# The running maximum of the decay matrix as three bf16 parts on 96 partitions, with one bf16 product for each head

## The chip, the cores and the metric

The kernel runs on the 8 cores of one Trainium2 chip. All cores run the same program on their own share of the data, and no core waits for another. The metric is the device time in microseconds (us) of the slowest core. TensorE (PE in the profile) multiplies matrices into the 8 PSUM banks, VectorE (DVE) and ScalarE (ACT) work elementwise, GpSimd (POOL) and SyncE (SP) start transfers.

## What is computed

The reference is one layer of a decoder: a half-step SwiGLU FFN, a mixer, a second half-step FFN, for 4 prompts of 4096 tokens and 128 single-token samples. The mixer has four mLSTM heads and a sliding-window attention. The change touches the mLSTM alone, which goes through a prompt in chunks of 128 tokens:

```python
bcum = jnp.cumsum(fj, axis=1)
log_inter = bcum + m[:, None, :]
log_intra = bcum[:, :, None, :] - bcum[:, None, :, :] + ij[:, None, :, :]
log_intra = jnp.where(causal, log_intra, -jnp.inf)
m_t = jnp.maximum(log_inter, jnp.max(log_intra, axis=2))
w_inter = jnp.exp(log_inter - m_t)
scores = jnp.einsum('bthd,bshd->btsh', qj, kj) * jnp.exp(log_intra - m_t[:, :, None, :])
```

With B = bcum, a = i - B and G the running maximum of a (and of the carried maximum), m_t is B + G, and the exponent of the decay matrix is a[s] - G[t]: B drops out. So the kernel needs, for each head, G[t] laid along the free axis and repeated on all 128 partitions.

## The kernel before

**Work of a core.** Two cores share a prompt. Each runs 7 passes of the FFN, over 8, 8, 6, 5, 5, 5 and 6 tiles of 128 rows (first FFN, a mixed pair of passes, second FFN), and 32 mixer chunks. Chunks 0 to 10 (`c < FULL`) only carry the state on; chunks 11 to 31 are computed in full, and those 21 alone build a decay matrix. The mixer work of the core's 16 sample rows lies in the same stage as chunks 0 to 10. In an FFN pass, PE forms a gate product (`g`, L987) and an up product (`u`, L994) for each of 22 weight blocks and two column tiles, ACT and DVE turn these into the activation, and the down products (`dn`, L1004) follow group by group.

**What sets the order.** Nothing is scheduled at run time. `plan()` lists every step with its engine, a duration (a table of numbers written by hand), the steps that must come first, and a rank; `Plan.run` steps through time and puts on each free engine, for PE the able step of lowest rank, for the others the one that became able first. On PE a mixer step of chunk c has rank 1 + c/100 and an FFN step rank 8 or 9: the mixer goes first when it can, and the FFN fills. An FFN step may hold 4 of the 8 banks, a mixer step the other 4. The result is a fixed order for each engine, which the engines then run at their own pace, held by semaphores. So a changed number in the table can change the order of everything behind it.

**The steps that the change touches**, for a full chunk c:

- `gate` (PE, L1024) projects the two gates to 4 rows each; ACT forms log-sigmoid in `gts[:, 0, :]`; DVE (L1693 to L1707) scans B, forms a, scans the maximum G into `gts[:, 3, :]` and copies what is carried. `gts` is 32-bit, on 4 partitions, one for each head.
- `scal` (PE, L1054 to L1058) transposes these rows, DVE (`scal`, L1724 to L1732) takes the columns, ACT (`scal2`, L1402) the exponentials, then come `scal2`, `vw` and the state update `upd`.
- `D` (PE, L1072, L1073) repeats G over all partitions: for each head a product of `sel(hd)`, a column of the 32-bit identity repeated 128 times (4 x 128), with `gts[:, 3, :]` (4 x 128), and then one bf16 product that adds 1e30 above the diagonal. ACT takes exp(a - G) to `DT`, DVE multiplies it into the scores (`S`), and `num`, `sm`, the norm (`rms1`, `rms2`), `ybm`, `yT` and the output projection `wo` (L1186) follow.
- The names of the attention steps are `qa`, `ka`, `sc`, `P`, `PT`, `pv`. Of these `sc` is the longest on DVE (a mask, a maximum and three small steps, L1604, L1867, L1869).

The `gate` of chunk c waits on DVE for `D` of chunk c - 1, since it overwrites G.

Of the kernel before, what the change touches and what calls it, by code (L numbers as in the profile page):

```python
# [7 lines left out]
BF16 = mybir.dt.bfloat16  # L8
I32 = mybir.dt.int32
AF = mybir.ActivationFunctionType  # L10
ALU = mybir.AluOpType
AX = mybir.AxisListType

D = 1024
# [67 lines left out]
FULL, XFIRST, XLAST = 11, 22, 32  # L82
# [178 lines left out]
def plan():  # L261
# [56 lines left out]
    def mixer(c):  # L318
        full = c >= FULL
        behind = ('SP', ('xl', 15)) if 2 <= c < 8 else ('SP', ('xl', 21)) if c == 10 else None  # L320
        r = 1 + c / 100
        pe, act, dve = (lambda *n: ('PE', n)), (lambda *n: ('ACT', n)), (lambda *n: ('DVE', n))
        has = lambda f: f if c else None
        was = lambda f: f if c > FULL else None
        m = lambda e, name, us, *first, **kw: put(e, (name, c), us, *first, rank=r, **kw)
# [10 lines left out]
        m('PE', 'hT', 0.55, dve('hn', c), reader='ACT')  # L336
        m('ACT', 'hT', 1.05, pe('hT', c), *[has(pe(n, c - 1)) for n in ('gate', 'k', 'v')], *[was(pe(n, c - 1)) for n in ('o', 'q', 'ka', 'qa')])
        m('PE', 'gate', 0.55, act('hT', c), has(pe('scal', c - 1)), was(pe('D', c - 1)), reader='DVE')
        m('ACT', 'gate', 0.65, pe('gate', c), has(dve('gate', c - 1)), c == FULL and dve('rebase'))
        m('DVE', 'gate', 2.6, act('gate', c), c == FULL and ('SP', ('bi',)))  # L340
        m('PE', 'k', 1.75, act('hT', c), has(pe('upd', c - 1)), was(pe('sm', c - 1)), was(pe('kT', c - 1)), reader='ACT')
        m('ACT', 'k', 0.65, pe('k', c))
# [13 lines left out]
        if full:  # L356
            m('PE', 'q', 2.0, act('hT', c), *[was(pe(n, c - 1)) for n in ('S', 'qC', 'sm')], reader='ACT')
            m('ACT', 'q', 0.65, pe('q', c), c == FULL and act('fold', 15))
            m('PE', 'kT', 0.35, act('k', c), was(pe('S', c - 1)), reader='ACT')
            m('ACT', 'kT', 0.6, pe('kT', c), c == FULL and act('fold', 15))  # L360
            m('PE', 'D', 1.4, dve('gate', c), dve('scal', c), was(dve('S', c - 1)), was(dve('rms1', c - 1)), reader='ACT')
            m('ACT', 'D', 1.6, pe('D', c), c == FULL and act('fold', 15))
            m('PE', 'qa', 1.75, act('hT', c), was(pe('qaT', c - 1)), was(act('qa2', c - 1)), reader='DVE')
            m('ACT', 'qa', 1.25, pe('qa', c), c == FULL and act('fold', 15))
            m('DVE', 'qa', 0.75, act('qa', c))
            m('ACT', 'qa2', 0.65, dve('qa', c), *[was(dve('sc', c - 1, hp)) for hp in range(4)], *[was(act('P', c - 1, hp)) for hp in range(4)])
            m('PE', 'qaT', 0.35, act('qa', c), *[was(pe('sc', c - 1, hp)) for hp in range(4)], reader='ACT')
            m('ACT', 'qaT', 0.6, pe('qaT', c))
            m('PE', 'S', 0.35, act('kT', c), act('q', c), act('D', c), was(pe('num', c - 1)), was(pe('sm', c - 1)), reader='DVE')
            m('DVE', 'S', 0.75, pe('S', c), act('D', c))  # L370
            m('PE', 'qC', 0.35, act('q', c), act('upd', c - 1), act('scal2', c), was(dve('ybm', c - 1)), reader='DVE')
            m('DVE', 'qC', 0.75, pe('qC', c), act('scal2', c))
            m('PE', 'num', 0.35, dve('S', c), dve('v', c), dve('qC', c), reader='DVE')
            m('DVE', 'num', 0.75, pe('num', c), dve('qC', c))
            m('PE', 'sm', 0.5, dve('S', c), dve('scal2', c), act('q', c), act('k', c), was(dve('sm', c - 1)), dve('upd', FULL - 1), was(dve('rms2', c - 1)), reader='DVE')
            m('DVE', 'sm', 1.6, pe('sm', c))
# [152 lines left out]
def write_program(counted, PLAN):  # L529
# [9 lines left out]
    def sb(name, shape, dt=F32):  # L539
        return es.enter_context(nc.sbuf_tensor("sb_" + name, list(shape), dt))  # L540
# [50 lines left out]
    nmc = sb("nmc", [128, 8]); gonc = sb("gonc", [128, 4])  # L591
    gkb = sb("gkb", [128, 64]); gkq = sb("gkq", [128, 64])
    sel = lambda hd: identf[0:4, hd:hd + 1].to_broadcast([4, 128])
    scal = sb("scal", [128, 160])
    mu_p = scal[:, 0:4]; nT = scal[:, 4:8]; den = scal[:, 8:12]; t4a = scal[:, 12:16]; t4b = scal[:, 16:20]; ssh = scal[:, 20:24]
    comb = scal[:, 24:28]; car = scal[0:4, 28:32]; car2 = scal[0:4, 32:36]
# [348 lines left out]
    def _(e):  # L945
# [20 lines left out]
        for it in P.orders['PE']:  # L966
# [100 lines left out]
            elif k == 'D':  # L1067
                c = it[1]
                take(b, act, 'D', c)
                e.wait_ge(*dve.at('G', c))  # L1070
                for hd in range(4):
                    e.matmul(ps[:, hd * 128:(hd + 1) * 128], sel(hd), gts[:, 3, :], start=hd == 0, stop=False)  # L1072
                m = e.matmul(ps[:, :], identb[:, :], maskb[:, :].unsqueeze(1).to_broadcast([128, 4, 128]), start=False, stop=True)  # L1073
                m.then_inc(*pe.up('D', c))
            elif k == 'kaT':
# [220 lines left out]
    def _(e):  # L1296
# [4 lines left out]
        for it in P.orders['ACT']:  # L1301
# [78 lines left out]
            elif k == 'gate':  # L1380
# [2 lines left out]
                e.wait_ge(*pe.at('gate', c))  # L1383
                if c:
                    e.wait_ge(*dve.at('G', c - 1))
                e.activation(ee, ps[0:4, 0:128], AF.Exp, bias=car[:, 2:3], scale=-1.0).then_inc(*act.up())
                own()
                e.activation(ee, ee, AF.Ln, bias=1.0).then_inc(*act.up('sp', c))
# [210 lines left out]
    def _(e):  # L1599
        def own():  # L1600
            e.wait_ge(*dve.now())

        def tt(*a):
            return e.tensor_tensor(*a)  # L1604
# [8 lines left out]
        for it in P.orders['DVE']:  # L1613
# [40 lines left out]
            elif k == 'mixbeg':  # L1654
# [8 lines left out]
                e.memset(vA3.rearrange("p c h d -> p (c h d)"), 1.0)  # L1663
                e.memset(kaT3[2], 0.0)
                e.memset(gts[:, 0, :], 0.0)
                e.tensor_scalar(nsnk, snkb, -1.0, None, ALU.mult)
                e.tensor_scalar(car[:, 2:3], car[:, 2:3], -1.0, None, ALU.mult)
                tt(car[:, 3:4], car[:, 3:4], amask[0:4, 0:1], ALU.add)
# [15 lines left out]
            elif k == 'gate':  # L1684
# [20 lines left out]
                e.tensor_scalar(dg, identf[0:4, 0:4], G_[:, 127:128], None, ALU.mult)  # L1705
                e.tensor_copy(car[:, 0:1], B_[:, 127:128])
                e.tensor_copy(car[:, 1:2], G_[:, 127:128]).then_inc(*dve.up('G', c))  # L1707
            elif k == 'v':
                c = it[1]
                e.wait_ge(*pe.at('v', c))  # L1710
# [493 lines left out]
```

## Time and profile before

| | us |
|---|---|
| median of 3 runs | 1957.59 |
| lowest and highest of them | 1956.55, 1963.69 |
| the profiled execution, its own time | 1958.87 |
| its span, first to last instruction, slowest core (3) | 1957.3 |
| spans of the other cores | 1944.8 to 1952.7 |
| PE busy | 1855.2 (95%) |
| DVE busy | 1285.0 (66%) |
| ACT busy | 1058.0 (54%) |

Busy time is the union of an engine's instructions. The profile is one execution, read on core 3. Three stages matter here: up to about 285 us there is only FFN, from there to about 680 us the chunks without a decay matrix and the samples go along with it, and from 680 to 1740 us the 21 full chunks do.

### The profile page before, as it was taken

To read this page: it belongs to the slowest core of one execution; us is meant where nothing else is said; L and a number is where in the kernel's file an instruction comes from. 1 tells how busy PE (TensorE), PEld (TensorE's weight loads), DVE (VectorE), ACT (ScalarE), POOL (GpSimd) and SP (SyncE) were. 2 spreads that over 40 slices of the span, in tenths; PEclk is the share of its full clock that TensorE was granted. 3 is DMA by queue.
4 is the path that set the end of the run, shared out by engine and by line. 5 is a ranking of instruction groups with operands and counts; after the bars stand their busy time and mean duration, and the time that the engine had idled before them with its cause. 6 is when DMAs were issued, how large, how long until landed. Compare 5 with 4: busy or idle time off the path is not lost.

```text
span 1957.3 us, 44830 instructions; the slowest of 8 cores (1944.8 to 1957.3 us)
## 1 busy us (share of the span) xinstructions
PE 1855.2 (95%) x12829; PEld 1077.9 (55%) x12829; DVE 1285.0 (66%) x3238; ACT 1058.0 (54%) x2328; POOL 172.5 (9%) x270
## 2 busy tenths in 40 slices
PE   4999998998999999999999999999999999999998
PEld 3556554443345565655665655665655565555554
DVE  4442357877975777785687776677765777755444
ACT  5531146432246675765766766766755676564333
POOL 1001000000000100101110101100001000011110
PEclk9999999998998999999999999999999999999999
DMA  9855485355478653535543636642558254376554
GB/s 225 217 120 92 71 206 110 87 98 109 102 159 216 173 109 88 139 67 138 123 97 67 120 67 152 129 89 64 109 108 192 47 130 92 79 149 135 81 93 119
DMA packets 90642, 233.35 MB, mean 119 GB/s; under 512 B 8660, under 2 KB 30472, under 8 KB 89192
## 3 DMA queue, kind: packets, MB, share of 16 engines
q0 software_dynamic: 48048, 137.56, 40.1%
q1 hardware_dynamic: 42360, 92.93, 14.2%
q8 instruction: 116, 1.90, 0.4%
q14 instruction: 118, 0.97, 0.2%
HBM read 313.41 MB, written 45.65 MB: 183 GB/s over the span
## 4 chain that ended last, share of the span: by engine, by line
PE 74%; DVE 13%; issue 5%; ACT 4%; DMA 3%; DVEq 1%; ACTq 0%; SPq 0%; POOL 0%; POOLq 0%
PE ps L1004 19%; PE ps L987 17%; PE ps L994 16%; PE ps L956 8%; PE ps L1186 3%; PE ps L962 2%; DVE sb_xr L1653 1%; DVE sb_sg L1604 1%; DVE sb_scal L1604 1%; DVE sb_actb L1604 1%; DVE sb_scal L1867 1%; DVE ps L1604 1%; PE ps L1072 1%; DMA sb_xm<-y,sb_rowt 1%; DVE sb_mix L1604 1%
## 5 line engine op out<-in xcount | busy, mean ns | idle before, releaser
L987 PE MATMUL ps<-sb_hT,sb_ring 128*128 128x320 bf16 (+5 forms) x2640 | 472.9, 322 | 20.0 <-DVE sb_sg L1604 11.9
L994 PE MATMUL ps<-sb_hT,sb_ring 128*128 128x320 bf16 (+5 forms) x2640 | 472.6, 322 | 14.0 <-DVE sb_actb L1604 6.6
L1004 PE MATMUL ps<-sb_ring,sb_actb 128*128 128x512 bf16 (+1 forms) x1980 | 452.3, 380 | 12.5 <-DVE sb_actb L1604 9.7
L987 PEld LDWEIGHTS ps<-sb_hT,sb_ring 128*128 128x128 bf16 x2640 | 252.4, 98 | 177.9 <-issue 32.3
L994 PEld LDWEIGHTS ps<-sb_hT,sb_ring 128*128 128x128 bf16 x2640 | 252.2, 98 | 169.1 <-issue 24.9
L1338 ACT ACTIVATE sb_sg<-ps 128x320 f32<-128x320 f32 (+5 forms) x276 | 132.6, 480 | 336.4 <-PE ps L987 235.2
L1004 PEld LDWEIGHTS ps<-sb_ring,sb_actb 128*128 128x128 bf16 (+1 forms) x1980 | 186.2, 98 | 230.3 <-issue 24.3
L1653 DVE SCALAR_TENSOR_TENSOR sb_xr<-ps,sb_xr 128x512 f32<-128x512 f32 x344 | 231.1, 686 | 91.7 <-PE ps L1004 87.8
L1604 DVE TENSOR_TENSOR sb_actb<-sb_sg,ps 128x320 bf16<-128x320 f32 (+4 forms) x330 | 177.1, 537 | 136.1 <-PE ps L994 99.6
L1604 DVE TENSOR_TENSOR sb_sg<-sb_sg,ps 128x320 f32<-128x320 f32 (+5 forms) x276 | 148.3, 538 | 139.1 <-ACT sb_sg L1342 136.0
L956 PE MATMUL ps<-sb_win,sb_mix 128*128 128x512 bf16 (+1 forms) x1024 | 220.4, 361 | 2.3 <-DVE sb_mix L1604 0.8
L1340 ACT ACTIVATE sb_sg<-sb_sg 128x320 f32<-128x320 f32 (+5 forms) x276 | 141.9, 514 | 26.2 <-ACT sb_sg L1338 1.1
L1342 ACT ACTIVATE sb_sg<-sb_sg 128x320 f32<-128x320 f32 (+5 forms) x276 | 141.9, 514 | 25.9 <-ACT sb_sg L1340 0.7
L956 PEld LDWEIGHTS ps<-sb_win,sb_mix 128*128 128x128 bf16 x1024 | 95.4, 98 | 94.9 <-issue 5.5
L900 POOL DMA_DIRECT2D sb_ring<-wgu x110 | 60.1, 550 | 855.9 <-PE ps L994 403.1
L1336 ACT ACTIVATE sb_sg<-ps 128x352 f32<-128x352 f32 (+1 forms) x54 | 24.8, 459 | 120.4 <-PE ps L987 119.6
L1519 ACT ACTIVATE sb_mix<-ps,sb_scal 128x256 bf16<-128x256 f32 x168 | 84.2, 551 | 0.0
L1186 PE MATMUL ps<-sb_wout,sb_mix 128*128 128x512 bf16 x336 | 76.4, 379 | 0.4 <-ACT sb_mix L1529 0.4
L1526 ACT ACTIVATE sb_mix<-ps 128x512 bf16<-128x512 bf16 x84 | 49.7, 592 | 41.2 <-PE ps L1160 40.9
L1624 DVE SCALAR_TENSOR_TENSOR sb_hn<-sb_xr,sb_statF,sb_gain 128x1024 bf16<-128x1024 f32 x43 | 55.0, 1280 | 18.8 <-ACT sb_statF L1322 18.6
L1604 DVE TENSOR_TENSOR sb_scal<-sb_scal 128x2 f32<-128x2 f32 (+2 forms) x296 | 46.0, 161 | 30.9 <-ACT sb_scal L1508 1.7
L1604 DVE TENSOR_TENSOR ps<-ps,sb_swamb 128x512 f32<-128x512 f32 x84 | 58.3, 694 | 11.7 <-PE ps L1152 4.2
(280 smaller groups left out, 2057.8 us busy)
## 6 DMA issues: line engine op xcount, KB each, us to landing
sb_ring<-wgu POOLq DMA_DIRECT2D x110, 512.0 KB, 6.9
sb_ring<-wd POOLq DMA_DIRECT2D x55, 512.0 KB, 7.0
sb_ring<-wgux POOLq DMA_DIRECT2D x44, 512.0 KB, 6.2
y<-sb_xr SPq DMA_DIRECT2D x43, 512.0 KB, 5.1
sb_mix<-win SPq DMA_DIRECT2D x8, 1426.0 KB, 14.7
sb_xr<-xin SPq DMA_DIRECT2D x22, 512.0 KB, 14.5
sb_ring<-wdx POOLq DMA_DIRECT2D x22, 512.0 KB, 7.3
x<-sb_xm SPq DMA_DIRECT2D x14, 512.0 KB, 2.7
```

The costliest lines, as they stand in the source:

```text
L900: e.dma_start(out=ring[:, n % RING, :], in_=by_pass(p, wgu1_d, wgux_d, wgu2_d)[j]).then_inc(d_w[n % RING].sem, 16)
L956: m = e.matmul(psb[bk][:, 0:n], hTr[:, dc, :], winv[:, dc, c0:c0 + n], start=dc == 0, stop=dc == 7)
L987: m = e.matmul(ps[:, 0:w], wgu(p, j)[:, 0, dc, :], hTv(p)[:, dc, t0:t0 + w], start=dc == 0, stop=dc == 7)
L994: m = e.matmul(ps[:, 0:w], wgu(p, j)[:, 1, dc, :], hTv(p)[:, dc, t0:t0 + w], start=dc == 0, stop=dc == 7)
L1004: m = e.matmul(ps[0:nt, :], actv[:, jl, i * 128:i * 128 + nt], wd(p, gi, jl)[:, half * 512:(half + 1) * 512], start=jl == 0, stop=jl == nj ...
L1186: m = e.matmul(ps[:, :], yTt[:, fc, :], woutv[:, fc, half * 512:(half + 1) * 512], start=fc == 0, stop=fc == 7)
L1338: e.activation(sg[:, s2, 0:w], ps[:, 0:w], AF.Exp, scale=-1.0).then_inc(*act.up())
L1340: e.activation(sg[:, s2, 0:w], sg[:, s2, 0:w], AF.Ln, bias=1.0).then_inc(*act.up())
L1342: e.activation(sg[:, s2, 0:w], sg[:, s2, 0:w], AF.Exp, scale=-1.0).then_inc(*act.up('sg', p, j, t_))
L1519: a = e.activation(Pb[:, g_, :], pb[:, g_ * 256:(g_ + 1) * 256], AF.Exp, bias=negm[:, hd:hd + 1], scale=rq[:, hd:hd + 1])
L1604: return e.tensor_tensor(*a)
L1653: e.scalar_tensor_tensor(xh, ps[0:rows(p, i), :], 0.5, xh, ALU.mult, ALU.add).then_inc(*dve.up('acc', p, gi, i, half))
```

## The change

`G` is written as the sum of three bf16 numbers. A new DVE step `gp` rounds G to bf16 (rows 0 to 3 of a new tile `gp`, 96 partitions), subtracts that from G, rounds the rest (rows 32 to 35), subtracts again and rounds the rest of that (rows 64 to 67). The remaining rows are zero. A 32-bit number has 24 bits of mantissa and a bf16 number 8, so three parts hold it whole. `sel3` is a bf16 tile of 96 x 4 with the identity's first 4 columns in each of its three groups of 32 rows, so that one product of `sel3[:, hd]`, repeated 128 times, with `gp` adds the three parts of a head. `D` thus has four bf16 products of 96 x 128 by 96 x 128 in place of four 32-bit ones of 4 x 128 by 4 x 128. The rest goes through `gts[:, 0, :]`, so ACT's `gate` of the next chunk waits for `gp`. `D` waits for `gp` in place of G. The table gets a DVE step `gp` of 1.1 us and 0.65 us instead of 1.4 us for `D`.

```diff
-        m('ACT', 'gate', 0.65, pe('gate', c), has(dve('gate', c - 1)), c == FULL and dve('rebase'))
+        m('ACT', 'gate', 0.65, pe('gate', c), has(dve('gate', c - 1)), was(dve('gp', c - 1)), c == FULL and dve('rebase'))
+        if full:
+            m('DVE', 'gp', 1.1, dve('gate', c), was(pe('D', c - 1)))
...
-            m('PE', 'D', 1.4, dve('gate', c), dve('scal', c), was(dve('S', c - 1)), was(dve('rms1', c - 1)), reader='ACT')
+            m('PE', 'D', 0.65, dve('gp', c), dve('scal', c), was(dve('S', c - 1)), was(dve('rms1', c - 1)), reader='ACT')
...
+    gp = sb("gp", [96, 128], BF16); sel3 = sb("sel3", [96, 4], BF16)
...
-                e.wait_ge(*dve.at('G', c))
+                e.wait_ge(*dve.at('gp', c))
                 for hd in range(4):
-                    e.matmul(ps[:, hd * 128:(hd + 1) * 128], sel(hd), gts[:, 3, :], start=hd == 0, stop=False)
+                    e.matmul(ps[:, hd * 128:(hd + 1) * 128], sel3[:, hd:hd + 1].to_broadcast([96, 128]), gp[:, :], start=hd == 0, stop=False)
...
+                if c > FULL:
+                    e.wait_ge(*dve.at('gp', c - 1))
...
+                e.memset(gp[:, :], 0.0)
+                for k_ in range(3):
+                    e.tensor_copy(sel3[32 * k_:32 * k_ + 32, :], identf[0:32, 0:4])
...
+            elif k == 'gp':
+                c = it[1]
+                r_, G_ = gts[:, 0, :], gts[:, 3, :]
+                e.wait_ge(*dve.at('G', c))
+                if c > FULL:
+                    e.wait_ge(*pe.at('D', c - 1))
+                e.tensor_copy(gp[0:4, :], G_).then_inc(*dve.up())
+                own()
+                tt(r_, G_, gp[0:4, :], ALU.subtract).then_inc(*dve.up())
+                own()
+                e.tensor_copy(gp[32:36, :], r_).then_inc(*dve.up())
+                own()
+                tt(r_, r_, gp[32:36, :], ALU.subtract).then_inc(*dve.up())
+                own()
+                e.tensor_copy(gp[64:68, :], r_).then_inc(*dve.up('gp', c))
```

`own()` waits for DVE's own instruction before. The `mixbeg` step, where the memset and the three copies stand, runs once, ahead of chunk 0.

The order of steps is the same up to the first full chunk. From there on it differs on every engine. First DVE at chunk 26, from the gate's last copies on. The last two `4x1` copies carry B and G. Before:

```order
L1706 COPY sb_scal<-sb_mix 4x1
L1707 COPY sb_scal<-sb_mix 4x1
L1604 TENSOR_TENSOR sb_actb<-sb_sg,ps 128x320
L1604 TENSOR_TENSOR sb_xm<-sb_xm,ps 128x512
L1604 TENSOR_TENSOR sb_scal<-sb_scal 128x4
L1604 TENSOR_TENSOR ps<-ps,sb_swamb 128x512
L1867 TENSOR_REDUCE sb_scal<-ps 128x2
```

With the change, in the same place (line numbers are those of the changed kernel; L1609 is what L1604 was):

```order
L1714 COPY sb_scal<-sb_mix 4x1
L1715 COPY sb_scal<-sb_mix 4x1
L1609 TENSOR_TENSOR ps<-ps,sb_swamb 128x512
L1890 TENSOR_REDUCE sb_scal<-ps 128x2
L1892 SCALAR_TENSOR_TENSOR sb_scal<-sb_scal 128x2
L1609 TENSOR_TENSOR sb_scal<-sb_scal 128x2 x2
L1722 CAST sb_gp<-sb_mix 4x128
L1609 TENSOR_TENSOR sb_mix<-sb_mix,sb_gp 4x128
L1726 CAST sb_gp<-sb_mix 4x128
L1609 TENSOR_TENSOR sb_mix<-sb_mix,sb_gp 4x128
L1730 CAST sb_gp<-sb_mix 4x128
L1737 CAST sb_mix<-ps 128x512
```

The five instructions of `gp` stand behind an attention step and ahead of the cast of `v` and of `scal`. In all 21 chunks `gp` stands behind `gate` and ahead of `scal`, with up to six other steps between `gate` and `gp`.

Then PE at `D` of chunk 26. Before:

```order
L987 MATMUL ps<-sb_hT,sb_ring 128x320 x8
L1072 MATMUL ps<-sb_mix,sb_identf 128x128 x4
L1073 MATMUL ps<-sb_maskb,sb_identb 128x512
L1169 MATMUL ps<-sb_mix 128x65
L1170 MATMUL ps<-sb_mix 128x65
```

With the change:

```order
L1068 MATMUL ps<-sb_identb,sb_mix 128x128 x4
L1075 MATMUL ps<-sb_gp,sb_sel 128x128 x4
L1076 MATMUL ps<-sb_maskb,sb_identb 128x512
L997 MATMUL ps<-sb_hT,sb_ring 128x320 x8
L990 MATMUL ps<-sb_hT,sb_ring 128x320 x8
```

`D` stood behind a gate product of the FFN and ahead of an attention product; now it stands right behind the transposes of k, and an up and a gate product of the FFN follow (L990 and L997 are what L987 and L994 were).

## Rows read from the trace of the kernel before

**Rows 1.** The page, busy times and the granted clock in 40 slices.

```profile
PE 1855.2 (95%) x12829; PEld 1077.9 (55%) x12829; DVE 1285.0 (66%) x3238; ACT 1058.0 (54%) x2328; POOL 172.5 (9%) x270
PEclk9999999998998999999999999999999999999999
```

**Rows 2.** Busy time by stretch: length, then us (instructions) by engine, PE clock, DMA.

```profile
680.00:1740.00 1060.00, 1015.19 (x7932) 632.19 (x7930) 769.43 (x2164) 694.29 (x1637) 100.50 (x148) 1.00 0.49 106
```

**Rows 3.** The page's chain that ended last, by engine and by line.

```profile
PE 74%; DVE 13%; issue 5%; ACT 4%; DMA 3%; DVEq 1%; ACTq 0%; SPq 0%; POOL 0%; POOLq 0%
PE ps L1004 19%; PE ps L987 17%; PE ps L994 16%; PE ps L956 8%; PE ps L1186 3%; PE ps L962 2%; DVE sb_xr L1653 1%; DVE sb_sg L1604 1%; DVE sb_scal L1604 1%; DVE sb_actb L1604 1%; DVE sb_scal L1867 1%; DVE ps L1604 1%; PE ps L1072 1%; DMA sb_xm<-y,sb_rowt 1%; DVE sb_mix L1604 1%
```

**Rows 4.** That chain in order of time, 680 to 1740 us: start, us, what.

```profile
684.76 1.08 PE ps L1072 x8
...
841.36 0.48 DVE sb_mix L1701
...
1685.38 1.08 PE ps L1072 x8
```

**Rows 5.** Timeline of PE at `D` of chunk 26: start, us, instruction.

```profile
1407.80 1.15 PE L1072 MATMUL ps<-sb_mix,sb_identf 4*128 4x128 f32 x8
1408.88 0.39 PE L1073 MATMUL ps<-sb_maskb,sb_identb 128*128 128x512 bf16 x1
1409.11 0.19 PE L1169 MATMUL ps<-sb_mix 128*128 128x65 bf16 x1
```

**Rows 6.** PE groups, shapes apart: busy us, mean ns of one, idle before.

```profile
L962 PE MATMUL ps<-sb_mix,sb_win 128*128 128x128 bf16 x672 | 41.0, 219 | 1.5 <-DVE sb_sc L1724 1.1 <-DVE sb_mix L1604 0.4
L1072 PE MATMUL ps<-sb_mix,sb_identf 4*128 4x128 f32 x168 | 24.1, 282 | 0.4 <-ACT sb_sc L1402 0.2 <-DVE sb_sc L1738 0.2
```

**Rows 7.** DVE groups, shapes apart, the same columns.

```profile
L2074 DVE CAST sb_mix<-sb_mix 16x128 bf16<-16x128 f32 x2 | 0.3, 211 | 0.1
L1604 DVE TENSOR_TENSOR sb_mix<-sb_mix,sb_identf 16x128 f32<-16x128 f32 x1 | 0.3, 280 | 0.1
L1706 DVE COPY sb_scal<-sb_mix 4x1 f32<-4x1 f32 x32 | 4.3, 134 | 0.0
L1754 DVE CAST sb_mix<-ps 128x128 bf16<-128x128 f32 x20 | 5.6, 280 | 0.0
```

**Rows 8.** Timeline of DVE in the gate step of chunk 26.

```profile
1388.83 0.47 DVE L1695 TENSOR_TENSOR_SCAN sb_mix<-sb_onesf,sb_scal,sb_mix 4x128 f32<-4x128 f32 x1
1389.41 0.34 DVE L1699 SCALAR_TENSOR_TENSOR sb_mix<-ps,sb_scal,sb_mix 4x128 f32<-4x128 f32 x1
1389.86 0.47 DVE L1701 TENSOR_TENSOR_SCAN sb_mix<-sb_mix,sb_scal 4x128 f32<-4x128 f32 x1
1390.44 0.28 DVE L1704 SCALAR_TENSOR_TENSOR sb_mix<-sb_mix 4x128 f32<-4x128 f32 x1
```

**Rows 9.** PE's largest wait, 680 to 1740 us: us in total, times, longest.

```profile
PE ps L987 <- DVE sb_sg L1604: 8.1, 8, 2.0
```

**Rows 10.** Busy time in 50 us stretches from 700 to 1700, four of 20, and their sum.

```profile
1050.00:1100.00 50.00, 49.14 (x375) 29.15 (x374) 41.02 (x117) 28.23 (x70) 6.35 (x9) 1.00 0.40 91
1350.00:1400.00 50.00, 49.43 (x398) 31.32 (x397) 39.26 (x120) 30.67 (x79) 4.74 (x7) 1.00 0.52 116
1450.00:1500.00 50.00, 47.55 (x335) 30.27 (x334) 24.43 (x44) 28.75 (x59) 6.04 (x9) 1.00 0.71 165
1550.00:1600.00 50.00, 45.99 (x383) 30.77 (x384) 37.22 (x113) 33.03 (x82) 4.25 (x6) 0.97 0.42 86
...
sum 1000.00, PE 957.09 PEld 595.78 DVE 732.83 ACT 656.73 POOL 94.67; mean PE 47.85 PEld 29.79 DVE 36.64 ACT 32.84 POOL 4.73
```

**Rows 11.** Sum of 20 stretches of 5 us, each behind a scan of G (L1701).

```profile
sum 100.00, PE 97.03 PEld 60.15 DVE 77.68 ACT 44.07 POOL 8.39; mean PE 4.85 PEld 3.01 DVE 3.88 ACT 2.20 POOL 0.42
```

**Rows 12.** Timeline of PE, 384-column products of the FFN, without a wait.

```profile
686.00 1.46 PE L987 MATMUL ps<-sb_hT,sb_ring 128*128 128x384 bf16 x8
687.30 1.46 PE L994 MATMUL ps<-sb_hT,sb_ring 128*128 128x384 bf16 x8
```

## The prediction, made before the changed kernel was run

> **What bounds the kernel now.** I read the page first, then the stage in which the change acts, then the chain that ended last, and only then single instructions.
>
> The page shows PE busy for 95% of the span, DVE for 66% [rows 1]. The granted clock is 9 tenths or more in all but two of 40 slices, so there is little clock to win or lose. The change acts between 680 and 1740 us. There PE is busy 1015.2 of 1060 us and idle 44.8, and DVE is busy 769.4, which is 73% [rows 2]. A busy PE could still be a slow PE, so I look at its pace. Eight products of 384 columns follow eight others after 1.30 us [rows 12], 0.16 us for each. That is 384 columns at 2.4 GHz, the upper of the clock's two levels. So PE works at full pace and nearly without a gap.
>
> The chain that ended last says the same: 74% of it is PE, 13% DVE, and `D`'s 32-bit products appear in it by name with 1% [rows 3]. In order of time, 17 of the 21 `D` are on the chain, each with 1.08 us; the first and the last are shown [rows 4]. The DVE scan of G is on it in only 3 of the 20 chunks of this stage, the first at 841.36 us [rows 4]. So PE time saved in `D` is mostly time on the path, and DVE time added behind the gate is mostly beside it.
>
> **Part 1: the products of `D`.** The records of L1072 start at 1407.80 us and the mask product L1073 at 1408.88 [rows 5]: 1.08 us for the four heads, two records for each. The mask product holds PE for 0.23 us until the next one starts [rows 5]; it stays. No row shows a bf16 product with 96 rows and a repeated stationary column. The nearest is L962, a bf16 product of 128 x 128 by 128 x 128 with new weights each time: 672 of them are busy 41.0 us [rows 6], 0.061 us each. Four make 0.24 us. The other end is that a new product costs as much as one 32-bit record, 1.08 / 8 = 0.135 us, so 0.54 us for four. I take 0.24, since shape and type are those of L962 but for the missing rows. The saving is 1.08 - 0.24 = 0.84 us for each chunk and 17.6 us for 21 (at the other end 0.54 and 11.3).
>
> The Trainium skill's page "TensorE: Matmul & The Clock Gate", section "Back-to-back issue gap", gives about 81 ns for each 128-column product in a stream with new weights. By that four cost 0.32 us, the saving would be 15.9 us and the forecast below 1.7 us later. The row of this kernel is measured with the same stream, and decides.
>
> **Part 2: the step `gp` on DVE.** It is five instructions on 4 x 128 elements, each waiting for the one before. The nearest rows are a cast from 32 bits to bf16 in SBUF over 128 columns with 0.211 us, and a 32-bit tensor-tensor step over 128 columns with 0.280 us [rows 7]. Between dependent instructions 0.11 us pass: L1695 starts at 1388.83 and takes 0.47, L1699 starts at 1389.41, and the two steps behind it show the same [rows 8]. So `gp` costs 3 x 0.211 + 2 x 0.280 + 5 x 0.11 = 1.74 us. A cast could cost as little as a copy of one column, 0.134 us, or as much as a cast out of PSUM, 0.280 [rows 7]; that bounds `gp` by 1.51 and 1.95 us. For 21 chunks it is 36.5 us of DVE (31.7 to 41.0), twice what PE saves. DVE's load in the stage goes from 73% to 76%.
>
> What lies behind it? Queued behind `gp` on DVE are `v`, `scal` and the FFN's two multiplications, for which PE and ACT wait. PE's largest wait in the stage is already on the FFN multiplication, 8.1 us in 8 times [rows 9]. Two readings price it. First, the gate step, 2.5 us in one piece, is a test of the same kind in the same place: in the 20 stretches of 5 us behind its scan, PE is busy 97.03 of 100 us [rows 11], while over 700 to 1700 us it is busy 95.7% [rows 10]. A long block on DVE in this place has not made PE wait more. Second, stretches of 50 us with much DVE work do not have more PE idle time than others: DVE is busiest in 1050 to 1100 us with 41.02, and PE idles 0.86 there; DVE does least in 1450 to 1500 with 24.43, and PE idles 2.45 [rows 10]. So the cover is the bank buffers between PE and DVE. It is gone where the scan is itself on the chain: I charge the full 1.74 us in those 3 chunks, 5.2 us. For the denser queue elsewhere I let PE's 44.8 us of idle time grow as DVE's load does, by 36.5 / 769.4 = 4.7%, which is 2.1 us.
>
> **Part 3: the waits.** `D` waits for `gp` in place of G. `gp` stands ahead of `scal` on DVE in every chunk, and `D` needs `scal` anyway through its place in the order, so I expect no wait on PE. At the other end PE would stand for the whole of `gp` in each chunk, and behind `D` are queued FFN products; that is the first rival. ACT's `gate` waits for the `gp` of the chunk before, which ended some 40 us earlier: nothing. The memset and three copies in `mixbeg` run once, in a stage where PE is on the down products of the first pass; less than 1 us of DVE by the rows of a copy, and nothing on the path.
>
> **Part 4: the order.** From the first full chunk on the planner puts a different order on all engines. No row can price it. The size of what it can move is in the trace: PE's idle time in 50 us stretches lies between 0.57 us and 4.01 us, the stretches at 1350 and 1550 [rows 10]. For 20 values such a span of 3.4 us goes with a scatter of about 0.9, so two independent orders would differ by about 0.9 x square root of 40 = 6 us in their sum. I take zero for the centre and 6 us for the width.
>
> **The sum.** 1958.9 (the profiled execution) - 17.6 + 5.2 + 2.1 = 1948.6 us. The median is 1.3 us below that execution, so the forecast is **1947.3 us**, 0.5% less than before. The whole effect stands close to what a measurement of this kernel can tell from no change, about 0.5% or 9.8 us (below 1947.8 or above 1967.4).
>
> **Rivals.**
>
> *DVE takes over (slower).* The place is the DVE queue between `gate` and `scal`. If PE's banks are full there, every chunk waits for `gp`: 36.5 - 17.6 = +18.9 us, 1976.5 us. It decides against the change from 17.6 / 1.74 = 10 of 21 chunks on, and shows as slower by over 0.5% from 16 on. For it: DVE is busy 41 of 50 us in the densest stretch and has 0.11 us behind each dependent instruction besides. Against it: rows 11, and 3 scans in 20 on the chain.
>
> *The order eats the gain.* The mechanism of part 4 with a bad sign: one scatter up gives 1953 us, two 1959. Nothing in the profile speaks for or against the sign.
>
> *The whole gain.* The cover holds everywhere, or the new order is a better one: 1957.6 - 17.6 = 1940.0 us. For it: rows 11 show less idle time behind the block than elsewhere. Against it: 4 of 21 `D` are not on the chain, and what PE saves there is given back at the next wait.
>
> *The products do not get as cheap as thought.* At 0.135 us each the saving is 11.3 us: 1957.6 - 11.3 + 7.3 = 1953.6 us. For it: no row has this shape. Against it: L962's 0.061 us.
>
> *PE time does not bind.* Weight loads are busy only 632 of 1060 us in the stage [rows 2], 60%. If PE had that much room, the saving would be worth nothing and the added DVE work would remain: 1957.6 + 7.3 = 1964.9 us. This is how the Trainium skill's page "Perfetto Trace Analysis", section "Identifying the Most-Contended Engine", would judge PE: not by matmul busy time but by the busy share of LDWEIGHTS. Against it stand rows 12, the pace of PE, and rows 4.
>
> **Chances.** The forecast case 0.40, the whole gain 0.17, the order 0.19, DVE 0.12, PE time not binding 0.07, dearer products 0.05. Faster by over 0.5% takes the whole gain, 0.6 of the forecast case (its centre is just inside the bound) and a little of the order: 0.43. Slower by over 0.5% is DVE alone, 0.12. Within 0.5%: 0.45. The range reaches from 1936 us (the whole gain with two thirds of a scatter more) to 1964 us (the order at its worst); it leaves out DVE's case and parts of the others, some 0.2.
>
> **What would show it.** In the new profile the four bf16 products should start within 0.25 us and the mask product right behind them. PE's busy time should fall by 17 to 18 us. The five `gp` instructions should take 1.5 to 2.0 us from the first start to the last end, and DVE's busy time should rise by about 25 us (1.19 x 21). PE's idle time between 680 us and the end of the full chunks should grow from 44.8 to between 50 and 55 us; 63 us would mean that the gain is gone, and that should be seen as waits of L987, L994 and L1004 on DVE multiplications. A wait in front of `D` on the last cast of `gp` would make part 3 wrong. The prediction is wrong as a whole if PE idle time moves by more than 15 us either way.

## The result: slower by 1.5%

| | before | changed |
|---|---|---|
| median, us | 1959.3 | 1989.0 |
| profiled execution, us | 1958.9 | 1983.7 |
| spans of the cores, us | 1944.8 to 1957.3 | 1966.3 to 1982.2 |
| granted clock of the cores, mean | 0.991 to 0.996 | 0.986 to 0.993 |

The ratio is 1.0147, with a 95% interval of 1.0114 to 1.0180. The forecast was 1947.3 us and at most 1964. Where disturbed executions lift a median or a ratio below (e1, e4, e10, e18), the profiled execution is given and called so; it compares with the 1958.9 us of the profiled execution before.

### The profile after

The page of the changed kernel, engines (answers to [rows 1]), and the chain that ended last by engine (answers to [rows 3]):

```profile
PE 1847.6 (93%) x12745; PEld 1066.8 (54%) x12745; DVE 1309.3 (66%) x3347; ACT 1059.2 (53%) x2328; POOL 173.6 (9%) x270
PE 67%; DVE 16%; issue 7%; ACT 6%; DMA 3%; DVEq 1%; ACTq 0%; SPq 0%; POOL 0%; POOLq 0%
```

PE's busy time fell by 7.6 us (slowest core against slowest core, 3 before and 2 after), not by the 17 to 18 forecast; DVE's rose by 24.3, as forecast (25). Of the chain, 7 points have left PE: DVE has gained 3, ACT 2, issue 2.

The stretch of [rows 2] in the changed kernel:

```profile
680.00:1740.00 1060.00, 988.08 (x7692) 607.70 (x7690) 780.85 (x2235) 680.12 (x1604) 99.93 (x146) 0.99 0.48 104
```

PE is idle 71.9 of 1060 us, 27.1 more than before; the prediction had 50 to 55 and called itself wrong as a whole beyond 15 more. And 7692 product records stand in it where before had 7932, 240 fewer. Part of that is no lost work: a 32-bit product left two records and a bf16 one leaves one, four fewer for each `D`, and some 21 `D` lie in the stretch, so 84 of them. The rest is work that has moved out of the stretch, to a later time. So most of the loss arises here.

Two steps came out as forecast. PE at `D` of chunk 26 (answers to [rows 5]):

```profile
1419.14 0.38 PE L1075 MATMUL ps<-sb_gp,sb_sel 96*128 96x128 bf16 x4
1419.37 0.38 PE L1076 MATMUL ps<-sb_maskb,sb_identb 128*128 128x512 bf16 x1
1419.59 1.25 PE L997 MATMUL ps<-sb_hT,sb_ring 128*128 128x320 bf16 x8
```

The four products take 0.23 us (forecast 0.24). DVE in the same chunk:

```profile
1411.88 0.21 DVE L1722 CAST sb_gp<-sb_mix 4x128 bf16<-4x128 f32 x1
1412.20 0.28 DVE L1609 TENSOR_TENSOR sb_mix<-sb_mix,sb_gp 4x128 f32<-4x128 f32 x1
1412.58 0.22 DVE L1726 CAST sb_gp<-sb_mix 4x128 bf16<-4x128 f32 x1
1412.90 0.28 DVE L1609 TENSOR_TENSOR sb_mix<-sb_mix,sb_gp 4x128 f32<-4x128 f32 x1
1413.28 0.22 DVE L1730 CAST sb_gp<-sb_mix 4x128 bf16<-4x128 f32 x1
1413.61 0.69 DVE L1737 CAST sb_mix<-ps 128x512 bf16<-128x512 f32 x1
```

From 1411.88 to the start of the next step at 1413.61 it is 1.73 us (forecast 1.74). PE had no wait in front of `D`. And yet `gp` is on the chain: its first cast stands in the chain in order of time in 9 of 21 chunks, of which this is one.

```profile
1411.88 0.23 DVE sb_gp L1722
```

Who PE waited for, 680 to 1760 us (answers to [rows 9]):

```profile
PE ps L990 <- DVE sb_sg L1609: 5.8, 6, 2.0
PE ps L1182 <- DVE sb_actb L1609: 4.8, 1, 4.8
PE ps L959 <- ACT sb_mix L1495: 3.5, 1, 3.5
PE ps L997 <- DVE sb_actb L1609: 3.0, 3, 1.4
PE ps L1088 <- ACT sb_mix L1468: 2.5, 1, 2.5
```

The FFN multiplications hold PE less than before (L990 5.8 us against 8.1 [rows 9]). The new waits are those of mixer steps, single and long, for ACT as well as for DVE. That looks like the order's doing, and e2 below shows that it is.

### The profile page after: what moved, and what is told of

Its sections match the earlier page's. It is cut to its first block, busy times and chain, and to the rows that moved or that the text cites. A ratio compares the mean times of both kernels' runs of the same rounds, so it can differ in the third digit from the quotient of the medians.

```text
span 1982.2 us, 44916 instructions; the slowest of 8 cores (1966.3 to 1982.2 us)
## 1 busy us (share of the span) xinstructions
PE 1847.6 (93%) x12745; PEld 1066.8 (54%) x12745; DVE 1309.3 (66%) x3347; ACT 1059.2 (53%) x2328; POOL 173.6 (9%) x270
## 4 chain that ended last, share of the span: by engine, by line
PE 67%; DVE 16%; issue 7%; ACT 6%; DMA 3%; DVEq 1%; ACTq 0%; SPq 0%; POOL 0%; POOLq 0%
PE ps L1007 18%; PE ps L990 16%; PE ps L997 15%; PE ps L959 6%; PE ps L1189 3%; PE ps L965 2%; DVE sb_xr L1658 2%; DVE sb_scal L1609 1%; DVE sb_scal L1890 1%; DVE ps L1609 1%; DVE sb_sg L1609 1%; DVE sb_mix L1609 1%; DVE sb_actb L1609 1%; DMA sb_wout<-sC 1%; ACT sb_sg L1343 1%
## 5 line engine op out<-in xcount | busy, mean ns | idle before, releaser
L990 PE MATMUL ps<-sb_hT,sb_ring 128*128 128x320 bf16 (+5 forms) x2640 | 473.7, 323 | 21.9 <-DVE sb_sg L1609 9.6
L997 PE MATMUL ps<-sb_hT,sb_ring 128*128 128x320 bf16 (+5 forms) x2640 | 473.5, 323 | 15.4 <-DVE sb_wout L1609 7.3
L990 PEld LDWEIGHTS ps<-sb_hT,sb_ring 128*128 128x128 bf16 x2640 | 252.3, 99 | 180.1 <-issue 33.3
L997 PEld LDWEIGHTS ps<-sb_hT,sb_ring 128*128 128x128 bf16 x2640 | 253.6, 99 | 172.0 <-issue 26.3
L1609 DVE TENSOR_TENSOR sb_actb<-sb_sg,ps 128x320 bf16<-128x320 f32 (+4 forms) x330 | 176.9, 537 | 131.8 <-PE ps L997 96.9
L1609 DVE TENSOR_TENSOR sb_sg<-sb_sg,ps 128x320 f32<-128x320 f32 (+5 forms) x276 | 148.4, 539 | 134.5 <-ACT sb_sg L1345 129.0
L912 POOL DMA_DIRECT2D sb_ring<-wd x55 | 39.4, 718 | 309.9 <-PE ps L997 233.9
L1609 DVE TENSOR_TENSOR ps<-ps,sb_swamb 128x512 f32<-128x512 f32 x84 | 58.4, 696 | 10.7 <-PE ps L1155 6.3
## 6 DMA issues: line engine op xcount, KB each, us to landing
sb_xr<-xin SPq DMA_DIRECT2D x22, 512.0 KB, 13.1
```

The lines of the kernel that those rows point to most:

```text
L990: m = e.matmul(ps[:, 0:w], wgu(p, j)[:, 0, dc, :], hTv(p)[:, dc, t0:t0 + w], start=dc == 0, stop=dc == 7)
L997: m = e.matmul(ps[:, 0:w], wgu(p, j)[:, 1, dc, :], hTv(p)[:, dc, t0:t0 + w], start=dc == 0, stop=dc == 7)
```

## The experiments

A kernel "in the order before" gets the steps of all engines from the old table, and `gp` is then put into DVE's list by hand.

### The change taken apart: work and order

e1, new work in the order before:

```diff
+    dv = P.orders['DVE']
+    for c in range(FULL, 32):
+        dv.insert(dv.index(('gate', c)) + 1, ('gp', c))
```

> The work of the changed kernel (gp on VectorE, bf16 products in D) in the order of the kernel before on all engines; gp stands right behind the gate step. Theory A, the new order costs the time: about 1947 us, 10 to 12 us under the kernel before, PE idle time of the full-chunk stage near 50 us. Theory B, VectorE's added load costs it: about 1985 us or more, as the changed kernel, idle time near 90 us.

Measured: the profiled execution 1983.9 us, 25 us over that of before (the lifted ratio is 1.0211, from 1.0121 to 1.0300). So the order is not needed to explain the loss.

e2, the 32-bit products and no `gp`, in the changed kernel's order:

```diff
             elif k == 'gp':
-                c = it[1]
...
+                pass
```

> The work of the kernel before (32-bit products, no gp) in the order of the changed kernel. Theory A: the order costs some 45 us by itself, about 2000 us. Theory B: the order costs nothing that can be told, 1950 to 1965 us.

Measured: 1988.7 us, 1.0145 (1.0123 to 1.0167). The new order alone costs the old work 28 us, with neither `gp` nor the short products in it. The changed kernel has the same order and the new work, and costs the same (1.0147). So both theories hold in part, and the two costs don't add up: the work costs 25 us in the old order, the order 28 us with the old work, both together 30. Why they don't add is open; that the order was planned for a `gp` and a short `D` is a guess that no run tests.

PE's largest waits in e2 are the two mixer steps that stood out in the changed kernel (core 5, 680 to 1745 us):

```profile
PE ps L1182 <- DVE sb_actb L1607: 4.8, 1, 4.8
PE ps L959 <- ACT sb_mix L1493: 4.2, 1, 4.2
```

There is no `gp` in e2, so these waits belong to the order.

e3, PE's part alone, in the order before:

```diff
+                if c >= FULL:
+                    e.tensor_copy(gp[0:4, :], G_)
...
             elif k == 'gp':
+                pass
```

> Only TensorE's part in the order before: the bf16 products over 96 rows, but of the three parts of G only the first is written, by one cast inside the gate step, so the decay matrix is only as exact as one bf16 number. It gives the worth of TensorE's saving alone. Both theories: 17.6 us less work, 1940 to 1944 us. If TensorE's time did not bind: 1957 to 1960 us.

Measured: 1953.8 us, 0.9973 (0.9961 to 0.9986), which is 5 us less. Neither reading: over two thirds of PE's saving vanish. The run isn't quite PE's part alone, since the cast in the gate step adds 0.13 us of DVE to each chunk (the next step starts so much later), 2.8 us in all. Even if DVE's part is paid in full, PE's saving is worth 8 of 17.6 us at most, an estimate.

e4, DVE's part alone (`gp` computed, `D` as before):

> Only VectorE's part in the order before: gp is computed and waited for, but D stays the 32-bit product. Theory A: 5 to 10 us over the kernel before, 1963 to 1969 us. Theory B: 36 us over it or more, about 1995 us or above.

Measured: the profiled execution 1992.9 us, 34 us over that of before; another one took 1990.0. `D` waited on DVE for 0.2 us in all, so it is not the wait in front of `D`. PE's waits for DVE elsewhere grew: on core 5, from 680 to 1745 us, those listed sum to 32.3 us before and 53.3 in e4, while its waits for ACT fell from 9.7 to 7.4.

### What the added DVE work costs

e5, the same with `gp` behind `vw`:

> As the run with VectorE's part alone in the order before (gp computed, D 32-bit), but gp stands behind vw, so behind v, scal and scal2, which the mixer's chain needs. Theory C, gp costs because it delays the chain gate - scal - vw (latency): most of the 30 us goes, 1960 to 1968 us. Theory D, VectorE's queue is full in the full-chunk stage and any work added to it is paid (throughput): 1985 us or more, each chunk later by 1.4 us as before.

Measured: 2028.5 us, 1.0343 (1.0312 to 1.0374). It can't tell queue from chain, as in 11 of the 21 chunks `D` came ahead of the end of `gp` and now waited for it (times in us and number of waits in front of `D`):

```profile
  DVE sb_gp L1731: 33.4, 11
```

These 33.4 us are a third cause that neither theory has; e9 and e10 ask the question again without it.

e6, the changed kernel's work in the order before, `gp` behind `scal`:

> The changed kernel's work in the order before with gp behind scal instead of behind gate. Theory C: 1955 to 1962 us. Theory D: 1980 us or more, as with gp behind the gate.

Measured: 1978.0 us, 1.0098 (1.0075 to 1.0120). Between the theories: behind `scal` the added work costs 19 us, against 25 behind `gate`.

e7, `D`'s products done twice:

```diff
                 for hd in range(4):
+                    e.matmul(ps[:, hd * 128:(hd + 1) * 128], sel(hd), gts[:, 3, :], start=True, stop=True)
+                for hd in range(4):
```

> The kernel before with the four 32-bit products of D done twice, 1.08 us more on TensorE in each of 21 chunks, 22.7 us. It measures what TensorE time of D is worth from the other side: if TensorE is the bound there, 1978 to 1982 us; if the saving was worth little because VectorE is late, 1960 to 1966 us.

Measured: 1978.0 us, 1.0096 (1.0072 to 1.0121): 19 us for 22.7 us of work. Added PE time is paid almost in full, where saved PE time gave between a third and a half.

e8, as e6 with a shorter `gp`:

```diff
-                tt(r_, G_, gp[0:4, :], ALU.subtract).then_inc(*dve.up())
-                own()
-                e.tensor_copy(gp[32:36, :], r_).then_inc(*dve.up())
+                tt(r_, G_, gp[0:4, :], ALU.subtract)
+                tt(gp[32:36, :], G_, gp[0:4, :], ALU.subtract).then_inc(*dve.up())
                 own()
-                tt(r_, r_, gp[32:36, :], ALU.subtract).then_inc(*dve.up())
-                own()
-                e.tensor_copy(gp[64:68, :], r_).then_inc(*dve.up('gp', c))
+                tt(gp[64:68, :], r_, gp[32:36, :], ALU.subtract).then_inc(*dve.up('gp', c))
```

> As the run before the last (new work, order before, gp behind scal), but gp is four instructions in three waits: the second part is written as bf16 straight by the subtraction, so about 1.3 us instead of 1.7. Theory D: 0.4 us less for each chunk, 8 us under that run. Theory C: 2 us or less under it.

Measured: 1972.8 us, 1.0053 (1.0031 to 1.0074), 9 us under e6 by the ratios and 5 by the medians, for some 0.4 us less DVE in each chunk. That is nearer to theory D's 8 us than to theory C's 2.

e9, e10 and e11 add five instructions of `gp`'s shape for which nothing waits, behind `gate`, behind `vw`, and in the last FFN pass:

```diff
+            elif k == 'gp':
+                e.tensor_copy(gp[0:4, :], identf[0:4, :]).then_inc(*dve.up())
+                own()
+                tt(gp[32:36, :], identf[0:4, :], gp[0:4, :], ALU.subtract).then_inc(*dve.up())
+                own()
...
```

> The kernel before, to which five instructions of the shape of gp are added on VectorE behind each of the 21 gate steps, for which nothing waits by a semaphore (D stays 32-bit and waits for G). Only the queue can carry its cost. If the queue is what costs: as the run with VectorE's part alone, about 1988 us, 1.4 us later for each chunk. If the semaphores (ACT's gate on gp, D on gp) cost: near 1965 us.

> The same five instructions behind each vw, again with nothing waiting for them; it repairs the run with gp behind vw, in which D waited. If any work added to VectorE in this stage is paid in full: 1988 us as behind the gate. If the place counts, since behind the gate it delays scal and the chain of the mixer: 1960 to 1972 us.

> The same 21 groups of five instructions, but in the last FFN pass, where there is no mixer work and VectorE is busy under half of the time: one behind each of 21 up products' multiplication. If VectorE is only full in the full-chunk stage: no change, 1957 to 1962 us. If each insertion delays TensorE wherever it stands: 1975 us or more.

Measured: e9 1983.5 us, 1.0122 (1.0097 to 1.0146), which is 24 us. e10 1986.1 us in the profiled execution, 27 over that of before. e11 0.9996 (0.9985 to 1.0007). So a block on DVE for which nothing waits carries 24 of the 34 us of e4; within the full-chunk stage the place does not matter much (24 and 27 us); where DVE has no mixer work the same load is free.

With one order, the distance of two scans of G measures the stage by itself. The line of the scan in core 5, of before and of e9, from chunk 12 to 31 (minimum, median and maximum in ns, first and last start in us):

```profile
L1701 DVE TENSOR_TENSOR_SCAN sb_mix<-sb_mix,sb_scal x20: 471/472/472, 709.6 to 1660.1; 4x128 f32<-4x128 f32 x20
```

```profile
L1708 DVE TENSOR_TENSOR_SCAN sb_mix<-sb_mix,sb_scal x20: 471/472/475, 717.2 to 1694.3; 4x128 f32<-4x128 f32 x20
```

On this core the 19 steps take 950.5 us before and 977.1 in e9, 26.6 more. One core can mislead: core 5 is the fastest core of before (1944.8 us) and the slowest of e9 (1980.6). Over the eight cores, the same two starts give 20.5 to 26.6 us more, 23.7 in the mean. The comparisons below go by this mean.

How long the inserted block holds DVE is read from the gate's last copy to the start of the next step. For chunk 17 on core 5, of before, e9 and e4:

```profile
997.80 0.13 DVE L1707 COPY sb_scal<-sb_mix 4x1 f32<-4x1 f32 x1
997.96 0.49 DVE L1604 TENSOR_TENSOR sb_actb<-sb_sg,ps 128x320 bf16<-128x320 f32 x1
```

```profile
1018.75 0.13 DVE L1714 COPY sb_scal<-sb_mix 4x1 f32<-4x1 f32 x1
1020.46 0.49 DVE L1608 TENSOR_TENSOR sb_actb<-sb_sg,ps 128x320 bf16<-128x320 f32 x1
```

```profile
1019.13 0.13 DVE L1716 COPY sb_scal<-sb_mix 4x1 f32<-4x1 f32 x1
1021.09 0.49 DVE L1610 TENSOR_TENSOR sb_actb<-sb_sg,ps 128x320 bf16<-128x320 f32 x1
```

It is 0.16, 1.71 and 1.96 us here; the means over the chunks and cores are 0.18, 1.78 and 2.08 us. So e9 adds 1.60 us to a chunk and e4 adds 1.90, as its `gp` first waits for the gate's last copy. That is 5.7 us more in 19 steps, and e4's stage is 6.5 us longer than e9's (30.2 more than before against 23.7). The difference of e4 and e9 is therefore mostly more time on DVE, and little is left for ACT's and PE's waits for `gp`.

### Is DVE the bound, then?

e12, the changed kernel with the short `gp` and 1.3 and 0.5 us in the planner's table:

> The changed kernel with gp in four instructions and the planner's table set to what was measured (gp 1.3 us, D 0.5 us), so with an order of its own. If the planner's wrong durations were to blame: below the kernel before, 1945 to 1955 us. If VectorE's queue is the price: like the same work in the order before, 1970 to 1980 us.

Measured: 1968.5 us, 1.0041 (1.0025 to 1.0057), 21 us under the changed kernel and between the two readings. It is level with e8's 1.0053, so this order is about as good as the old one. But it changes two things at once. The changed kernel's table had 1.1 us for `gp`, which takes 1.73, and no run has the long `gp` with a right number. How much of the changed kernel's loss comes from that number is not shown.

e13 and e14 leave out two of the four mask additions of `sc`, e14 with e3's edits too:

```diff
-                tt(s3, s3, swamb[:, 1 if c == FULL else 0, :].unsqueeze(1).to_broadcast([128, 2, 256]), ALU.add).then_inc(*dve.up())
+                if hp > 1:
+                    tt(s3, s3, swamb[:, 1 if c == FULL else 0, :].unsqueeze(1).to_broadcast([128, 2, 256]), ALU.add).then_inc(*dve.up())
                 own()
```

> The kernel before, in its own order, without the addition of the window mask in two of the four attention steps sc of each full chunk (that part of the computation is left out): 2 x 0.79 = 1.6 us less on VectorE in each chunk, 33 us in all, about what gp adds. If VectorE's queue holds the stage: 15 to 30 us faster, 1930 to 1945 us. If only additions cost, since any change disturbs the order: 1955 to 1960 us.

> The same two masks left out, and TensorE's part of the change with one of the three parts of G, as in the run with TensorE's part alone. If the two engines hold each other up, TensorE's saving is worth more here than the 5 us it gave alone: 10 to 15 us under the run without the masks. If it is worth little whatever VectorE does: 3 to 6 us under it.

Measured: e13 1950.0 us, 0.9952 (0.9936 to 0.9968); e14 1940.6 us, 0.9916 (0.9884 to 0.9947). Taking 33 us of DVE work away gave 9 us, less than the 15 expected of a bound. PE's saving on top gave 7 us by the ratios and 9 by the medians, between the two readings. The scans of core 5 of e3, e7, e13 and e14:

```profile
L1705 DVE TENSOR_TENSOR_SCAN sb_mix<-sb_mix,sb_scal x20: 470/472/474, 717.5 to 1666.7; 4x128 f32<-4x128 f32 x20
```

```profile
L1703 DVE TENSOR_TENSOR_SCAN sb_mix<-sb_mix,sb_scal x20: 470/471/476, 713.6 to 1682.3; 4x128 f32<-4x128 f32 x20
```

```profile
L1701 DVE TENSOR_TENSOR_SCAN sb_mix<-sb_mix,sb_scal x20: 470/471/474, 714.4 to 1658.2; 4x128 f32<-4x128 f32 x20
```

```profile
L1705 DVE TENSOR_TENSOR_SCAN sb_mix<-sb_mix,sb_scal x20: 470/471/473, 709.2 to 1643.1; 4x128 f32<-4x128 f32 x20
```

The stage of before, from scan to scan, takes 951.7 us in the mean of the eight cores. The changes, as mean and range over the cores:

| run | work changed in 19 steps, us | stage against before, us | paid or gained |
|---|---|---|---|
| e4, DVE added | 19 x 1.90 = +36.1 | +30.2 (27.5 to 32.7) | 84% |
| e9, DVE added | 19 x 1.60 = +30.4 | +23.7 (20.5 to 26.6) | 78% |
| e7, PE added | 19 x 1.08 = +20.5 | +16.2 (13.1 to 21.7) | 79% |
| e3, PE saved, 2.5 of DVE added | 19 x 0.85 = -16.2 | -2.5 (-3.4 to -1.2) | 15% |
| e13, DVE saved | 19 x 1.58 = -30.0 | -9.9 (-11.7 to -6.7) | 33% |
| e14, both saved | | -16.4 (-21.3 to -11.3) | 6.5 more than e13 |

The stage is held by neither engine alone. Work added to either is paid by about four fifths, and work taken from one gives a third or less. PE's 16 us are worth 2.5 us alone and 6.5 once DVE has less to do, with 1.0 to 10.2 on single cores and one profiled execution each. The gain is larger on seven of the eight cores; the whole times, 5 against 7 us with intervals that overlap, don't settle it.

### Moving a step, and the scatter of orders

e15 casts `v` on ScalarE, e16 adds that to e12:

```diff
-            m('DVE', 'v', 0.7, pe('v', c))
+            m('ACT', 'v', 0.65, pe('v', c))
```

> The kernel before with the cast of v (0.69 us, 32 times) moved from VectorE to ScalarE, with an order of its own by the planner. If VectorE holds the stage and ScalarE has room: 5 to 12 us faster, 1947 to 1954 us. If ScalarE's queue is as tight: 1960 us or slower.

> The change with gp in four instructions and the table as measured, and the cast of v on ScalarE, so that VectorE has 0.5 us more work in each full chunk than before instead of 1.7. If VectorE's added work is the price and TensorE's saving then comes through: 1950 to 1957 us, below the kernel before. Otherwise 1965 us or more, as the short gp with its own plan.

Measured: e15 1975.0 us, 1.0073 (1.0045 to 1.0100); e16 1957.6 us, 0.9993 (0.9981 to 1.0006). e16 is the best version with the exact three parts, 1.5% under the changed kernel and level with the one before. With DVE's added work cut from 1.7 to 0.5 us a chunk, the loss is gone, but no gain appears. The parts don't add up here either: e12 alone costs 8 us and e15 alone 14, each in an order of its own.

e17 and e18 change only `D`'s number in the table of before, to 1.3 and 1.5:

> The kernel before, with 1.3 us instead of 1.4 for D in the planner's table (measured: 1.31); the work is the same, the order differs from the first full chunks on. If orders scatter by 6 us as the prediction took it: within 1950 to 1966 us. If the old order is a rare good one: 1970 to 1990 us, as with the changed kernel's order.

> The kernel before, with 1.5 us instead of 1.4 for D in the table. The same two readings as for 1.3: 1950 to 1966 us, or 1970 to 1990 us. Both runs slower by over 10 us would speak for the rare order; one on each side for scatter.

Measured: e17 1964.0 us, 1.0027 (1.0011 to 1.0042); e18 1974.7 us in the profiled execution, 16 over that of before. Both are slower, by 5 and 16 us. The first lies in the reading of scatter and the second in that of the rare order, so neither reading holds for both. The scatter is larger than 6 us, and the 28 us of e2 are at the far end of it. Of five orders for the old work or nearly so (before, e2, e15, e17, e18) the one before is the fastest, and three of the four others lose 14 us or more. With so few orders, that it is a good one is likely and not shown.

## Why the prediction was wrong

**Part 1, the price of the products: right. Its worth: wrong.** 0.23 us against 0.24. But "PE time saved in `D` is mostly time on the path" failed. The chain did hold 17 of 21 `D`, yet in e3 17.6 us less PE work give 5.3 us, at most 8. A chain tells what ended last; it doesn't tell how close the next wait is. In e3 PE's listed waits in the stage grow, for DVE from 32.3 to 38.1 us and for ACT from 9.7 to 12.3 (core 5), so about half of what PE saves it then spends waiting.

The four products take 58 ns each. The Trainium skill's page "TensorE: Matmul & The Clock Gate", section "Back-to-back issue gap", has about 81 ns for a stream with new weights; the trace stays under it, as the row of L962 did.

**Part 2, the duration of `gp`: right (1.73 against 1.74 us). Its price: wrong.** The sum had 5.2 + 2.1 = 7.3 us for 36.5 us of added work; in the old order e9 measured 24 and e4 34 us. This is one of the two steps that failed most; the order of part 4 (28 us against none) is the other, and either cost by itself comes near the whole loss of 30 us. Two readings led to the low price. The 97.03 of 100 us behind the scans [rows 11] showed that PE was fed while an existing block ran; that block was part of the order and of its plan, and the reading said nothing of a block added to it. The comparison of busy and less busy stretches [rows 10] took a busy time of 41 of 50 us for room of 9. Most of that is the 0.1 us behind each dependent instruction, which the prediction named and then did not count. In the fullest stretch, 1050 to 1100 us, there are some 61 such gaps with 6.4 us in all, and DVE waited for another engine for 2.0 us (core 3, who waited for whom):

```profile
DVE sb_xm L1604 <- PE ps L1186: 2.0, 3, 1.0
```

Over the stage, DVE is idle for 290.6 of 1060 us, and the waits that the profile lists for it sum to 174. So its room was 16%, not 27.

**Part 3, the waits: right.** PE didn't wait for `gp` at `D`, and ACT's `gate` has no wait for it in the profile. e5 shows what a wait at `D` would have cost: 33.4 us for 11 of them.

**Part 4, the order: the size was wrong.** 6 us of scatter around zero, from the spread of idle time over stretches, against 5, 16 and 28 us measured, all to the slow side. The 28 us are those of the changed kernel's own order, with the old work in it (e2). The spread within one order doesn't tell how good that order is among others.

**The rivals.** "DVE takes over" came nearest, with 1976.5 us and 0.12; it took all of `gp` as paid and all of PE's saving as gained. In the old order, 65 to 93% of the one is paid and 30% of the other gained: 1957.6 + 24 to 34 - 5 = 1977 to 1987 us, and e1's profiled execution had 1983.9. That its figure also comes near the changed kernel's 1989.0 is in part luck, since it left out the order, which costs as much by itself. "The order eats the gain" had the right mechanism for e2 with a quarter of the size. "PE time does not bind" was half true. The Trainium skill's page "Perfetto Trace Analysis", section "Identifying the Most-Contended Engine", judges PE by MFU (the share of its peak arithmetic) and by the busy share of LDWEIGHTS. The latter is 60% in this stage; that fits what e3 gave and not what e7 cost.

**What stays open.** Why a saving on one engine gives 15 to 33% where an addition costs 78 to 84%. A fixed order in which both engines wait for each other at every tile would do that, since the later of two decides; the runs agree with it, but none shows it wait by wait. Nor is it settled why the costs of the work (25 us) and of the order (28 us) come to 30 together, and how much of e2's 28 us is an unlucky order and how much its being planned for other durations.

## What to carry to other kernels

In a kernel with a fixed order on all engines, the busy share overstates an engine's room. Here one busy for 41 of 50 us had 2 us left: count the gap behind each dependent small instruction, and measure the price of a microsecond by adding a dummy block before moving work there. Compare all cores, not one. Trading one microsecond of TensorE for two of VectorE was a loss here. When a planner makes the order, one change of a duration is a new order; put the new work into the old order by hand, and time both apart.

## What the runs showed of the hardware

The clock seems to have had a part in the loss. In the changed kernel PE waited 2.49 us at chunk 16 for ACT, and the granted clock fell behind it (PE in order of time, core 2, then the stretches around it):

```profile
946.98 0.39 PE L1075 MATMUL ps<-sb_gp,sb_sel 96*128 96x128 bf16 x4
947.20 0.38 PE L1076 MATMUL ps<-sb_maskb,sb_identb 128*128 128x512 bf16 x1
950.07 0.58 PE L1088 MATMUL ps<-sb_identb,sb_mix 128*128 128x128 bf16 x4 [2.49 <-ACT sb_mix L1468]
```

```profile
945.00:949.00 4.00, 2.58 (x16) 1.16 (x14) 1.59 (x6) 3.05 (x10) 0.00 (x0) 1.00 0.26 107
949.00:957.00 8.00, 5.89 (x43) 4.61 (x44) 4.76 (x10) 7.12 (x15) 0.00 (x0) 0.57 0.01 2
957.00:967.00 10.00, 9.32 (x93) 6.27 (x91) 7.20 (x25) 8.05 (x24) 0.57 (x1) 1.00 0.05 6
```

The figure behind the counts is the granted clock: 1.00, 0.57, 1.00. A mean of 0.57 over 8 us is the 1.2 GHz level for 86% of it and 2.4 GHz for the rest. Over the whole run the cores' clock was 0.991 to 0.996 before and 0.986 to 0.993 after. The medians of the eight cores are 0.994 and 0.988; 0.6% of 1958 us is 12 us of full-speed PE time, if PE was at work in all of it. So up to 12 of the 30 us may be this second cost of waiting, an estimate. The experiments agree: in e5, where PE waited most, the cores had 0.977 to 0.981, and in e7, which is 19 us longer by work and not by waits, 0.990 to 0.996. That PE's busy time fell by 7.6 us only would fit it too, since the same products take longer at the lower level. No run held the clock fixed, so its share in the loss is not shown.
